# Both halves of the heads written out; x and the first weight tiles prepared in turns

## The chip, the cores and the metric

One core of one Trainium2 chip runs the whole kernel. Times are device microseconds from the start to the end of one execution; a kernel's time is the median of its runs. The five engines work side by side, each through its own queue of instructions in order, and wait for each other through semaphores: TensorE (PE, with its weight loads PEld), VectorE (DVE), ScalarE (ACT), GpSimd (POOL) and SyncE (SP), which here issues all data transfers (DMA).

## The reference, cut to what matters

One decoder layer on 256 tokens of width 2048, float32. What the change touches is the projection of x and the two mixers behind it:

```
proj = einsum('bsd,df->bsf', h, w_in)            # 2048 x 19456
q_a, k_a, v_a, q_r, k_r, v_r, g_r, gate_a, gate_b = split(proj)
q_a, k_a = rotary(q_a), rotary(k_a)              # angles from positions
# dilated window attention (3 groups x 8 heads), retention (8 heads)
merged = sigmoid(gate_a) * (o_a @ w_branch_attn) + sigmoid(gate_b) * (o_r @ w_branch_ret)
x = layer_norm(ALPHA * x + merged @ w_out)
# then a mixture of 32 experts, top 2 in a group, and a second layer_norm
```

## The kernel before, in words

The kernel keeps x transposed in SBUF, as a high part XH and a low part XL of a reduced-precision format (fp32r), 16 blocks of 128 rows by 256 tokens. The projection streams w_in in tiles of 256 x 512 floats (512 KB). There are two halves of the heads, in each 19 chunks of 512 columns (CHUNKS), in each chunk 8 tiles (TPC), so 152 tiles (TILES) a half and 304 in all. Each tile passes a ring of four buffers:

- SP loads it into RAW (load_tile, L397; it waits on lo_done until the slot is free);
- ScalarE copies it to WH, the high part (split_high, L402: it waits for the load and for tile_used);
- VectorE subtracts to WL, the low part (split_low, L408, raising lo_done);
- TensorE does twelve matmuls, WH x XH, WL x XH, WH x XL for two row blocks and two token tiles (multiply_tile, L413, raising tile_used).

Before the tiles comes a head. SP issues positions (POSI), all constants (CST, 760 KB: masks, identity, inverse frequencies, scales), x in four quarters (XN), then the weights. VectorE works out the angles of both rotations (L1026 to L1061), with one sine by ScalarE in between (L854). TensorE transposes x in eight pairs of blocks, b = 0 to 7, into the eight PSUM banks (L529 to L536), four transposes each, raising x_turned; ScalarE copies each pair to XH (L855, x_high), VectorE subtracts to XL (L1063, x_low). TensorE waits for all eight (L537).

Then every engine runs a loop `Fori(0, 2) as half` whose body holds the 152 tiles written out, so that addresses and semaphore values that depend on the half are worked out in registers. Between the tiles each engine's body has the work of the heads at tile numbers fixed by hand: read_chunk (ScalarE empties a chunk's PSUM banks), rotate, turn, att_scores, att_turn, att_values, ret_scores and so on. The last chunk of a half (a gate chunk, L882) is read by ScalarE behind the last tile, at the end of the loop's body (L930). Behind both halves come the branch projections, the output projection, the router, and 32 experts whose weights stream through twelve slots (L450, L453).

The order inside a queue is the program's order. In ScalarE's body a tile's split_high stands first, then whatever else has that tile's number.

Of the kernel before, what the change touches and what calls it, by code (L numbers as in the profile page):

```python
# [108 lines left out]


EARLY_AT = (20, 25, 30)
EARLY_SLOTS = (4, 5, 9)


KEYS = NG * P + NG * SEQ
C_MASK, C_ID = 0, KEYS
C_TRI = C_ID + P
C_INV = C_TRI + P
NI = ROT_A + ROT_R
C_QS = C_INV + NI  # L120
C_KS = C_QS + 2 * TOK * HH
C_END = C_KS + 2 * TOK * HH
R_IOTA = 0
# [9 lines left out]
def constants():  # L133

    t = np.arange(P)
    first = np.zeros((P, C_END), np.float32)
    col = 0
    for tile in range(TOK):
# [31 lines left out]
def build(nc, x, positions, w_in, w_branch_attn, w_branch_ret, w_out, ln1_scale, ln1_bias,  # L170
# [167 lines left out]
    x_landed = [sem(f"x_landed{q}") for q in range(4)]  # L338
    pos_landed, c_landed = sem("pos_landed"), sem("c_landed")
    x_turned, x_high, x_low, red_done, trig_done = (sem("x_turned"), sem("x_high"), sem("x_low"),  # L340
# [90 lines left out]
    def _(sp):  # L431
        sp.dma_start(POSI[:], positions.rearrange("b (t p) -> p (b t)", p=P),
                     allow_slow_non_contiguous=True).then_inc(pos_landed, 16)
        sp.dma_start(CST[:], consts).then_inc(c_landed, 16)
        for q in range(4):
            sp.dma_start(XN[:, :, q * CH:(q + 1) * CH], x_rows[:, :, q * CH:(q + 1) * CH]).then_inc(x_landed[q], 16)
        sp.sem_inc(lo_done, RING)
        with sp.Fori(0, 2) as half:
            for c, (_, _, col, step) in enumerate(CHUNKS):
                for i in range(TPC):  # L440
                    load_tile(sp, half * TILES + c * TPC + i, i,
                              w_in_k[:, KT * i:KT * i + KT, bass.ds(half * step + col, CH)])
        def load_slot(item, expert, c):
# [81 lines left out]
    def _(pe):  # L525
        ident = CST[:, C_ID:C_ID + P]
        pe.sem_inc(w_used, 12)
        pe.wait_ge(c_landed, 16)
        for b in range(8):  # L529
            if b % 2 == 0:  # L530
                pe.wait_ge(x_landed[b // 2], 16)
            for k in (2 * b, 2 * b + 1):
                for t in range(TOK):
                    c0 = (k % 2) * SEQ + t * P
                    mm = pe.transpose(PS[:, b, c0:c0 + P], XN[:, t, k * P:(k + 1) * P], ident)
            mm.then_inc(x_turned, 1)  # L536
        pe.wait_ge(x_low, 8)  # L537

# [310 lines left out]
    def _(act):  # L849
        act.sem_inc(tile_used, RING)  # L850
        act.sem_inc(sums_read, 1)
        act.sem_inc(turn_read, 1)
        act.wait_ge(red_done, 1)
        act.activation(TRIG[:], RED[:], ACT.Sin).then_inc(trig_done, 1)  # L854
        for b in range(8):  # L855
            act.wait_ge(x_turned, b + 1)
            act.activation(XH[:, 2 * b:2 * b + 2].rearrange("p k n -> p (k n)"), PS[:, b],
                           ACT.Copy).then_inc(x_high, 1)

        def read_chunk(half, c):  # L860
# [17 lines left out]
            elif kind == "vr":  # L878
                act.activation(VR[:, g], src, ACT.Copy).then_inc(sums_read, 1)
            else:  # L880
                dst = GT[:, bass.ds(half, 1), g // 2, :, (g % 2) * CH:(g % 2 + 1) * CH]
                act.activation(dst.rearrange("p o t n -> p (o t) n"), src, ACT.Tanh,  # L882
                               scale=0.5).then_inc(sums_read, 1)

        def read_turn(half, n, kind, a, t):
            act.wait_ge(turned, half * NT + n + 1)
            if kind == "head":
                dst = OT[:, bass.ds(half * HH + a, 1)].rearrange("p o n -> p (o n)")
                src = PS[:, TB, 0:SEQ]
# [19 lines left out]
        def ret_read(half, h):  # L909
            act.wait_ge(r_turned, half * HH + h + 1)  # L910
            act.activation(RT[:, bass.ds(half * (2 * HH) + 2 * h, 2)].rearrange("p f n -> p (f n)"), PS[:, S2],
                           ACT.Copy).then_inc(r_read, 1)
# [111 lines left out]
    def _(dve):  # L1024

        dve.wait_ge(pos_landed, 16)  # L1026
        dve.wait_ge(c_landed, 16)
        dve.tensor_copy(POSF[:], POSI[:])
        dve.memset(HALFN[:], -0.5)
        dve.drain()  # L1030
        for t in range(TOK):
            dve.tensor_scalar(ANG[:, t], CST[:, C_INV:C_INV + NI], POSF[:, t:t + 1], None, ALU.mult)
        dve.drain()

        for f, quarter in ((0, 0.25), (1, 0.0)):
            dve.tensor_scalar(TURN[:, f], ANG[:], 1.0 / (2 * math.pi), quarter, ALU.mult, ALU.add)
        dve.drain()
        whole = 1.5 * 2.0 ** 23
        dve.tensor_scalar(TURN[:], TURN[:], whole, whole, ALU.add, ALU.subtract)
        dve.drain()  # L1040

        c1 = 6.28125
        c2 = float(np.float32(math.floor((2 * math.pi - c1) * 2 ** 21) / 2 ** 21))
        c3 = 2 * math.pi - c1 - c2
        for f in range(2):
            dve.scalar_tensor_tensor(RED[:, f], TURN[:, f], -c1, ANG[:], ALU.mult, ALU.add)
        dve.drain()
        dve.scalar_tensor_tensor(RED[:], TURN[:], -c2, RED[:], ALU.mult, ALU.add)
        dve.drain()
        dve.scalar_tensor_tensor(RED[:], TURN[:], -c3, RED[:], ALU.mult, ALU.add)  # L1050
        dve.drain()
        dve.tensor_scalar(RED[:, 0], RED[:, 0], math.pi / 2, None, ALU.add)
        dve.drain()
        dve.tensor_scalar(RED[:], RED[:], 3.1415925, -3.1415925, ALU.min, ALU.max).then_inc(red_done, 1)
        dve.wait_ge(trig_done, 1)
        for cos, sin, o, n in ((COS_A, SIN_A, 0, ROT_A), (COS_R, SIN_R, ROT_A, ROT_R)):
            dve.tensor_copy(cos[:, :, 0:n], TRIG[:, 0, :, o:o + n])
            dve.tensor_copy(cos[:, :, n:2 * n], TRIG[:, 0, :, o:o + n])
            dve.tensor_scalar(sin[:, :, 0:n], TRIG[:, 1, :, o:o + n], -1.0, None, ALU.mult)
            dve.tensor_copy(sin[:, :, n:2 * n], TRIG[:, 1, :, o:o + n])  # L1060
        dve.drain()  # L1061

        for b in range(8):  # L1063
            dve.wait_ge(x_high, b + 1)
            dve.tensor_tensor(XL[:, 2 * b:2 * b + 2].rearrange("p k n -> p (k n)"), PS[:, b],
                              XH[:, 2 * b:2 * b + 2].rearrange("p k n -> p (k n)").bitcast(F32),
                              ALU.subtract).then_inc(x_low, 1)

        def rotate(half, c):
# [17 lines left out]
            if kind in ("qr", "kr"):  # L1087
                dve.drain()
                c0 = C_QS if kind == "qr" else C_KS
                sc = CST[:, bass.ds(half * (TOK * HH) + c0, TOK * HH)].rearrange("p (t h) -> p t h", t=TOK)  # L1090
                last = dve.tensor_tensor(nat, nat, sc[:, :, :, None].broadcast_to((P, TOK, HH, DH)), ALU.mult)
# [8 lines left out]
        def att_mask(half, h):  # L1100
            dve.wait_ge(scored, half * HH + h + 1)
            dve.memset(NM[:], 0.0)
            n = NG * P
# [393 lines left out]
    def _(pool):  # L1497
# [9 lines left out]

        with pool.Fori(0, 2) as half:
            for h in range(HH):
# [51 lines left out]
```

## Time and profile before

| what | time |
|---|---|
| median of 3 runs | 2268.35 us (2266.76 to 2269.12) |
| span of the profiled execution | 2267.6 us |
| first weight matmul starts | 18.9 us |
| last matmul of the first half, first of the second | 478.2, 484.9 us |
| last matmul of the second half | 943.4 us |
| experts | from about 1230 us to the end |

Of the span TensorE is busy 90%, VectorE 42%, ScalarE 26%, GpSimd 2%. The share of busy time is an average over stages with different limits; so the profile is read by stages. A row of the timeline has start, length, engine, line and operation, output and inputs, and how many instructions it merges; in brackets how long the engine had been idle before it and what ended the wait. A row of the windows view has one stretch of time with the busy time of each engine in it.

### The profile page before, as it was taken

What the parts mean: (1) busy time and instruction counts of PE and PEld (TensorE: products, weight loads), DVE (VectorE), ACT (ScalarE), POOL (GpSimd) and SP (SyncE); (2) the same over time, 40 slices, a digit from 0 to 9 for tenths busy, and PEclk for the clock granted to TensorE, in tenths of its full rate; (3) what the DMA queues carried; (4) which work ended last, traced back from release to release, by engine and by line L of the source; (5) the groups of instructions that cost most, each with busy time, mean ns of one, the idle gap of its engine ahead of it and who ended that gap; (6) DMA issues with size and microseconds to landing.
All of it is one profiled execution on the core that took longest, in us unless ns stands there. A gap on an engine that the chain in (4) does not pass through costs nothing.

```text
span 2267.6 us, 26545 instructions
## 1 busy us (share of the span) xinstructions
PE 2038.8 (90%) x9110; PEld 1262.0 (56%) x9110; DVE 957.9 (42%) x1257; ACT 592.4 (26%) x736; POOL 43.9 (2%) x59
## 2 busy tenths in 40 slices
PE   7999999989999999999797888888888888888885
PEld 6888888878888888788574333322222232222221
DVE  5454545535444545555456333323332233322335
ACT  4444444334443443443333100000000000000000
POOL 0000000000000000000000000000000000000000
PEclk9999999999999999999897999999899989898987
DMA  6555555555555545566591899999999999999995
GB/s 225 179 188 174 163 172 159 168 167 185 186 167 177 167 160 165 167 223 216 132 352 75 321 399 399 399 396 397 399 399 399 395 397 399 399 398 395 398 399 231
DMA packets 280856, 617.23 MB, mean 272 GB/s; under 512 B 31680, under 2 KB 31680, under 8 KB 263872
## 3 DMA queue, kind: packets, MB, share of 16 engines
q1 hardware_dynamic: 280768, 616.12, 75.2%
q8 instruction: 48, 0.79, 0.1%
q14 instruction: 40, 0.33, 0.1%
HBM read 613.95 MB, written 2.10 MB: 272 GB/s over the span
## 4 chain that ended last, share of the span: by engine, by line
issue 57%; PE 18%; SPq 14%; DMA 7%; DVE 3%; ACT 1%; POOLq 0%; POOL 0%; DVEq 0%
SPq L450 13%; PE PS L767 8%; PE PS L784 7%; DMA W<-in_w_expert_up_dram 7%; DVE Z L1462 2%; PE PS L757 1%; PE PS L800 1%; DVE SG L1432 1%; SPq L453 0%; ACT TG L1004 0%; ACT HT L1006 0%; PE PS L775 0%; POOL RSTD L1506 0%; SPq L446 0%; ACT ZH L984 0%
## 5 line engine op out<-in xcount | busy, mean ns | idle before, releaser
L410 DVE TENSOR_TENSOR WL<-RAW,WH 128x1024 fp32r<-128x1024 f32 x384 | 456.7, 1221 | 441.0 <-ACT WH L406 440.0
L421 PE MATMUL PS<-WH,XH 128*128 128x512 f32 x1216 | 485.6, 399 | 16.4 <-DVE WL L410 16.4
L767 PE MATMUL PS<-W,XE 128*64 128x512 f32 x1984 | 446.1, 596 | 42.3 <-DMA W<-in_w_expert_up_dram 41.9
L423 PE MATMUL PS<-WH,XL 128*128 128x512 f32 x1216 | 475.8, 391 | 0.0
L422 PE MATMUL PS<-WL,XH 128*128 128x512 f32 x1216 | 475.0, 391 | 0.0
L406 ACT ACTIVATE WH<-RAW 128x1024 fp32r<-128x1024 f32 x384 | 393.7, 1056 | 275.0 <-PE PS L423 207.2
L767 PEld LDWEIGHTS PS<-W,XE 128*64 128x64 f32 x1984 | 135.1, 137 | 348.0 <-issue 236.2
L784 PE MATMUL PS<-W,HT 128*64 128x512 f32 x1024 | 288.1, 726 | 17.6 <-ACT HT L1006 17.6
L421 PEld LDWEIGHTS PS<-WH,XH 128*128 128x128 f32 x1216 | 229.5, 189 | 66.8 <-DVE WL L410 21.8
L423 PEld LDWEIGHTS PS<-WH,XL 128*128 128x128 f32 x1216 | 229.1, 188 | 49.5
L422 PEld LDWEIGHTS PS<-WL,XH 128*128 128x128 f32 x1216 | 229.6, 189 | 45.4
L1432 DVE SCALAR_TENSOR_TENSOR SG<-TG,PS 64x512 f32<-64x512 f32 x32 | 21.7, 680 | 438.6 <-ACT TG L1004 438.6
L784 PEld LDWEIGHTS PS<-W,HT 128*64 128x64 f32 x1024 | 85.7, 168 | 197.2 <-issue 196.6
L1462 DVE TENSOR_TENSOR Z<-PS,Z 128x1024 f32<-128x1024 f32 x128 | 149.6, 1217 | 4.4 <-PE PS L800 2.6
L800 PE MATMUL PS<-YH,GS 64*128 64x512 f32 x256 | 67.4, 523 | 83.6 <-DVE Z L1462 82.8
L1004 ACT ACTIVATE TG<-PS 64x512 f32<-64x512 f32 x32 | 19.0, 593 | 446.9 <-PE PS L767 446.9
L1453 DVE SCALAR_TENSOR_TENSOR YL<-PS,WROW,YH 128x512 fp32r<-128x512 f32 x64 | 45.1, 746 | 209.5 <-ACT YH L1011 209.5
L1011 ACT ACTIVATE YH<-PS,WROW 128x512 fp32r<-128x512 f32 x64 | 40.5, 685 | 293.8 <-PE PS L784 293.8
L800 PEld LDWEIGHTS PS<-YH,GS 64*128 64x128 f32 x256 | 26.0, 200 | 140.4 <-DVE Z L1462 112.2
L421 PE MATMUL PS<-WH,MH 128*128 128x512 f32 x128 | 53.8, 420 | 17.6 <-DVE WL L410 17.6
L800 PE MATMUL PS<-YL,GS 64*128 64x512 f32 x256 | 57.4, 444 | 0.3 <-DVE YL L1453 0.3
L1006 ACT ACTIVATE HT<-PS 128x256 f32<-128x256 f32 x32 | 12.3, 384 | 167.4 <-PE PS L775 167.4
(256 smaller groups left out, 1354.2 us busy)
## 6 DMA issues: line engine op xcount, KB each, us to landing
RAW<-in_w_in_dram SPq DMA_DIRECT2D x304, 512.0 KB, 4.5
W<-in_w_expert_gate_dram SPq DMA_DIRECT2D x256, 512.0 KB, 11.4
W<-in_w_expert_up_dram SPq DMA_DIRECT2D x256, 512.0 KB, 11.6
W<-in_w_expert_down_dram SPq DMA_DIRECT2D x128, 1024.0 KB, 13.8
RAW<-in_w_branch_ret_dram SPq DMA_DIRECT2D x32, 512.0 KB, 4.8
RAW<-in_w_out_dram SPq DMA_DIRECT2D x32, 512.0 KB, 8.0
RAW<-in_w_branch_attn_dram SPq DMA_DIRECT2D x16, 512.0 KB, 5.3
XN<-in_x_dram SPq DMA_DIRECT2D x4, 512.0 KB, 7.9
```

Of the source, the lines that this page charges most:

```text
L406: act.activation(WH[:, i % RING], RAW[:, i % RING], ACT.Copy).then_inc(hi_done, 1)
L410: dve.tensor_tensor(WL[:, i % RING], RAW[:, i % RING], WH[:, i % RING].bitcast(F32), ALU.subtract).then_inc(lo_done, 1)
L421: pe.matmul(PS[:, bank + t], hs, wh, start=first and j == 0, stop=False)
L422: pe.matmul(PS[:, bank + t], hs, wl, start=False, stop=False)
L423: mm = pe.matmul(PS[:, bank + t], ls, wh, start=False, stop=end)
L450: sp.dma_start(slot[:, m], src[:, bass.ds(expert, 1), KT * c:KT * c + KT, :] .rearrange("p e k h -> p (e k) h")).then_inc(w_landed[c], 16)
L767: mm = pe.matmul(PS[m * ROWS:(m + 1) * ROWS, 0], rows[:, k, 0:ROWS], slot[:, m, j], start=k == 0, stop=k == KD - 1)
L784: mm = pe.matmul(PS[m * ROWS:(m + 1) * ROWS, 2 + n], HT[:, b], W[:, 8 + b, col:col + CH], start=b == 0, stop=b == KH - 1)
L800: mm = pe.matmul(PS[:, 4 + 2 * n + m], GS[m * ROWS:(m + 1) * ROWS, t * P:(t + 1) * P], y[m * ROWS:(m + 1) * ROWS, n * CH:(n + 1) * CH], st ...
L1432: dve.scalar_tensor_tensor(SG[0:ROWS], TG[0:ROWS], 1.0, PS[0:ROWS, 0], ALU.add, ALU.mult)
L1453: dve.scalar_tensor_tensor(YL[:, n * CH:(n + 1) * CH], PS[:, 2 + n], WROW[:, 0:1], YH[:, n * CH:(n + 1) * CH].bitcast(F32), ALU.mult, ALU. ...
L1462: dve.tensor_tensor(z, PS[:, 4 + 2 * n:6 + 2 * n], z, ALU.add).then_inc(added, 1)
```

## The change

It does five things.

- The loop over the two halves is written out on all five engines: `half` is a number of the program, not a register.
- The constants are ordered anew (identity and frequencies first, the masks last) and loaded in two pieces: columns up to C_FIRST (106 KB) first of all, the rest behind tile 5, with a semaphore of its own (m_landed) that the attention mask waits for.
- SP issues the first constants, x's first quarter, weight tiles 0 and 1, x's second quarter, tile 2, third quarter, tile 3, fourth quarter, positions, then the other tiles.
- Pairs 0 and 1 of x are transposed and split before the tiles. Pair p + 2 is transposed by TensorE behind tile p (p = 0 to 5), copied to XH by ScalarE behind the split of tile p, and subtracted to XL by VectorE behind the low split of tile p. TensorE waits before tile p for x_low of pair p. Six PSUM banks (2 to 7) are used for it.
- VectorE's angles are cut into three parts behind tiles 2, 3 and 4, the sine stands on ScalarE behind tile 5, the tables of sine and cosine on VectorE behind tile 6.

The diff, cut to its core:

```
 @block.sync
+        def load_x(q):
             sp.dma_start(XN[:, :, q * CH:(q + 1) * CH], ...).then_inc(x_landed[q], 16)
         sp.sem_inc(lo_done, RING)
-        with sp.Fori(0, 2) as half:
+        sp.dma_start(CST[:, 0:C_FIRST], consts[:, 0:C_FIRST]).then_inc(c_landed, 16)
+        load_x(0)
+        for half in range(2):
             for c, (_, _, col, step) in enumerate(CHUNKS):
                 for i in range(TPC):
                     load_tile(sp, half * TILES + c * TPC + i, i, ...)
+                    if half == 0 and c == 0:
+                        if i in (1, 2, 3):
+                            load_x(i)
+                        if i == 3:
+                            sp.dma_start(POSI[:], ...).then_inc(pos_landed, 16)
+                        if i == 5:
+                            sp.dma_start(CST[:, C_FIRST:C_END], ...).then_inc(m_landed, 16)
...
 @block.tensor
-        for b in range(8):
+        def turn_x(b):
             if b % 2 == 0:
                 pe.wait_ge(x_landed[b // 2], 16)
+            if b >= X_BANKS:
+                pe.wait_ge(x_low, b - X_BANKS + 1)
             for k in (2 * b, 2 * b + 1):
                 for t in range(TOK):
-                    mm = pe.transpose(PS[:, b, c0:c0 + P], XN[...], ident)
+                    mm = pe.transpose(PS[:, 2 + b % X_BANKS, c0:c0 + P], XN[...], ident)
             mm.then_inc(x_turned, 1)
-        pe.wait_ge(x_low, 8)
+        turn_x(0)
+        turn_x(1)
...
-        with pe.Fori(0, 2) as half:
+        for half in range(2):
             for p in range(TILES):
...
+                if half == 0 and p < TPC:
+                    pe.wait_ge(x_low, p + 1)
                 mm = multiply_tile(pe, half * TILES + p, p, XH, XL, ...)
+                if half == 0 and p + 2 < TPC:
+                    turn_x(p + 2)
...
 @block.scalar
-        act.wait_ge(red_done, 1)
-        act.activation(TRIG[:], RED[:], ACT.Sin).then_inc(trig_done, 1)
-        for b in range(8):
+        def high_x(b):
             act.wait_ge(x_turned, b + 1)
             act.activation(XH[...], PS[...], ACT.Copy).then_inc(x_high, 1)
+        high_x(0)
+        high_x(1)
...
-        with act.Fori(0, 2) as half:
+        for half in range(2):
             for p in range(TILES):
                 split_high(act, half * TILES + p, p, half * (TILES // RING))
+                if half == 0 and p + 2 < TPC:
+                    high_x(p + 2)
+                if half == 0 and p == TRIG_AT:
+                    act.wait_ge(red_done, 1)
+                    act.activation(TRIG[:], RED[:], ACT.Sin).then_inc(trig_done, 1)
...
 @block.vector
+        dve.wait_ge(c_landed, 16)
+        low_x(0)
+        low_x(1)
...
-        with dve.Fori(0, 2) as half:
+        for half in range(2):
             for p in range(TILES):
                 split_low(dve, half * TILES + p, p)
+                if half == 0 and p + 2 < TPC:
+                    low_x(p + 2)
+                if half == 0 and p in ANGLES_AT:
+                    angles(ANGLES_AT.index(p))
+                if half == 0 and p == TABLES_AT:
+                    tables()
```

`X_BANKS` is 6, `ANGLES_AT` is (2, 3, 4), `TRIG_AT` is 5, `TABLES_AT` is 6. GpSimd's loop over the halves is written out in the same way.

## Rows read from the trace of the kernel before

**Rows 1.** Busy time by stretch: PE, PEld, DVE, ACT, POOL; granted clock, DMA share, GB/s.

```profile
20.00:478.00 458.00, 455.38 (x2107) 377.06 (x2105) 219.94 (x266) 189.87 (x213) 3.56 (x8) 1.00 0.54 175
478.00:485.00 7.00, 0.22 (x2) 0.07 (x1) 1.34 (x2) 4.74 (x5) 0.00 (x0) 0.75 0.02 5
485.00:943.00 458.00, 455.36 (x2108) 377.25 (x2108) 220.96 (x267) 190.87 (x214) 3.56 (x8) 1.00 0.53 175
...
1400.00:2200.00 800.00, 677.92 (x2954) 228.80 (x2951) 252.13 (x330) 56.70 (x101) 27.38 (x26) 0.91 1.04 398
```

**Rows 2.** Waits of SP's queue: total us, times, longest.

```profile
SPq L400 <- DVE WL L410: 906.6, 370, 13.0
```

**Rows 3.** Timeline of the head, 0 to 40 us.

```profile
5.99 0.17 DVE L1028 CAST POSF<-POSI 128x2 f32<-128x2 int32 x1 [5.99 <-DMA CST<-in_first_dram]
...
7.24 0.33 DVE L1039 TENSOR_SCALAR TURN<-TURN 128x320 f32<-128x320 f32 x1
...
7.29 1.09 PE L535 MATMUL PS<-CST,XN 128*128 128x128 f32 x4 [7.29 <-DMA XN<-in_x_dram]
...
8.84 0.49 DVE L1050 SCALAR_TENSOR_TENSOR RED<-TURN,RED 128x320 f32<-128x320 f32 x1
...
10.09 0.47 ACT L854 ACTIVATE TRIG<-RED 128x320 f32<-128x320 f32 x1 [7.83 <-DVE RED L1054]
10.47 2.74 ACT L857 ACTIVATE XH<-PS 128x512 fp32r<-128x512 f32 x5
...
11.64 0.69 DVE L1065 TENSOR_TENSOR XL<-PS,XH 128x512 fp32r<-128x512 f32 x1
...
15.26 1.28 ACT L406 ACT_TABLE_LOAD   x1
...
18.92 0.80 PE L421 MATMUL PS<-WH,XH 128*128 128x512 f32 x1 [4.36 <-DVE WL L410]
...
24.14 0.39 PE L421 MATMUL PS<-WH,XH 128*128 128x512 f32 x1
...
37.76 0.39 PE L421 MATMUL PS<-WH,XH 128*128 128x512 f32 x1
```

**Rows 4.** Timeline near 467 us: a turn, its copy by ScalarE, the next split.

```profile
466.65 0.60 PE L611 MATMUL PS<-CST,RN 128*128 128x128 f32 x4
...
467.00 0.48 PE L421 MATMUL PS<-WH,XH 128*128 128x512 f32 x1
...
467.39 0.60 ACT L911 ACTIVATE RT<-PS 128x512 f32 x1 [4.97 <-PE PS L611]
...
467.88 2.00 ACT L406 ACTIVATE WH<-RAW 128x1024 fp32r<-128x1024 f32 x2
...
468.96 1.22 DVE L410 TENSOR_TENSOR WL<-RAW,WH 128x1024 fp32r<-128x1024 f32 x1 [4.54 <-ACT WH L406]
```

**Rows 5.** Timeline of the turn between the halves.

```profile
478.29 1.02 ACT L882 ACTIVATE GT<-PS 128x1024 f32 x1 [8.41 <-PE PS L423]
481.27 1.28 ACT L406 ACT_TABLE_LOAD   x1 [1.96 <-issue]
482.57 3.90 ACT L406 ACTIVATE WH<-RAW 128x1024 fp32r<-128x1024 f32 x4
...
484.94 0.79 PE L421 MATMUL PS<-WH,XH 128*128 128x512 f32 x1 [6.78 <-DVE WL L410]
```

**Rows 6.** An expert's end: a timeline row of PE, and a stretch shortly behind it.

```profile
1294.74 0.50 PE L800 MATMUL PS<-YH,GS 64*128 64x512 f32 x2 [2.31 <-DVE Z L1462]
...
1298.00:1299.00 1.00, 1.00 (x4) 0.24 (x2) 0.75 (x4) 0.00 (x0) 0.00 (x0) 0.50 1.05 387
```

**Rows 7.** Stretches in which the granted clock came back, head and turn.

```profile
24.00:26.00 2.00, 2.00 (x10) 1.64 (x10) 0.56 (x1) 1.06 (x1) 0.00 (x0) 0.99 0.96 342
...
488.00:490.00 2.00, 2.00 (x9) 1.59 (x8) 0.28 (x1) 0.47 (x1) 0.00 (x0) 0.93 0.89 268
```

**Rows 8.** DMA of the weight tiles, from issue to landing.

```profile
DMA to landing us min/median/max: 3.4/4.6/11.3
```

More of the change, by code:

```diff
@@ L108 @@
 T4 = T3 + OUT
+X_BANKS = 6
+ANGLES_AT, TRIG_AT, TABLES_AT = (2, 3, 4), 5, 6
 EARLY_AT = (20, 25, 30)
@@ L115 @@
 KEYS = NG * P + NG * SEQ
-C_MASK, C_ID = 0, KEYS
-C_TRI = C_ID + P
-C_INV = C_TRI + P
+C_ID = 0
+C_INV = C_ID + P
 NI = ROT_A + ROT_R
-C_QS = C_INV + NI
+C_FIRST = C_INV + NI
+C_TRI = C_FIRST
+C_QS = C_TRI + P
 C_KS = C_QS + 2 * TOK * HH
-C_END = C_KS + 2 * TOK * HH
+C_MASK = C_KS + 2 * TOK * HH
+C_END = C_MASK + KEYS
 R_IOTA = 0
@@ L136, in constants @@
     first = np.zeros((P, C_END), np.float32)
-    col = 0
+    col = C_MASK
     for tile in range(TOK):
@@ L338, in build @@
     x_landed = [sem(f"x_landed{q}") for q in range(4)]
-    pos_landed, c_landed = sem("pos_landed"), sem("c_landed")
+    pos_landed, c_landed, m_landed = sem("pos_landed"), sem("c_landed"), sem("m_landed")
     x_turned, x_high, x_low, red_done, trig_done = (sem("x_turned"), sem("x_high"), sem("x_low"),
@@ L431, in _ @@
     def _(sp):
[L432 to L435, printed above, removed]
+        def load_x(q):
             sp.dma_start(XN[:, :, q * CH:(q + 1) * CH], x_rows[:, :, q * CH:(q + 1) * CH]).then_inc(x_landed[q], 16)
         sp.sem_inc(lo_done, RING)
-        with sp.Fori(0, 2) as half:
+        sp.dma_start(CST[:, 0:C_FIRST], consts[:, 0:C_FIRST]).then_inc(c_landed, 16)
+        load_x(0)
+        for half in range(2):
             for c, (_, _, col, step) in enumerate(CHUNKS):
@@ L441, in _ @@
                     load_tile(sp, half * TILES + c * TPC + i, i,
-                              w_in_k[:, KT * i:KT * i + KT, bass.ds(half * step + col, CH)])
+                              w_in_k[:, KT * i:KT * i + KT, half * step + col:half * step + col + CH])
+                    if half == 0 and c == 0:
+                        if i in (1, 2, 3):
+                            load_x(i)
+                        if i == 3:
+                            sp.dma_start(POSI[:], positions.rearrange("b (t p) -> p (b t)", p=P),
+                                         allow_slow_non_contiguous=True).then_inc(pos_landed, 16)
+                        if i == 5:
+                            sp.dma_start(CST[:, C_FIRST:C_END], consts[:, C_FIRST:C_END]).then_inc(m_landed, 16)
         def load_slot(item, expert, c):
@@ L534, in _ @@
                     c0 = (k % 2) * SEQ + t * P
-                    mm = pe.transpose(PS[:, b, c0:c0 + P], XN[:, t, k * P:(k + 1) * P], ident)
+                    mm = pe.transpose(PS[:, 2 + b % X_BANKS, c0:c0 + P], XN[:, t, k * P:(k + 1) * P], ident)
             mm.then_inc(x_turned, 1)
-        pe.wait_ge(x_low, 8)
+        turn_x(0)
+        turn_x(1)
         def chunk_read(half, c):
@@ L852, in _ @@
         act.sem_inc(turn_read, 1)
-        act.wait_ge(red_done, 1)
-        act.activation(TRIG[:], RED[:], ACT.Sin).then_inc(trig_done, 1)
-        for b in range(8):
+        def high_x(b):
             act.wait_ge(x_turned, b + 1)
-            act.activation(XH[:, 2 * b:2 * b + 2].rearrange("p k n -> p (k n)"), PS[:, b],
+            act.activation(XH[:, 2 * b:2 * b + 2].rearrange("p k n -> p (k n)"), PS[:, 2 + b % X_BANKS],
                            ACT.Copy).then_inc(x_high, 1)
+        high_x(0)
+        high_x(1)
         def read_chunk(half, c):
@@ L880, in read_chunk @@
             else:
-                dst = GT[:, bass.ds(half, 1), g // 2, :, (g % 2) * CH:(g % 2 + 1) * CH]
+                dst = GT[:, half:half + 1, g // 2, :, (g % 2) * CH:(g % 2 + 1) * CH]
                 act.activation(dst.rearrange("p o t n -> p (o t) n"), src, ACT.Tanh,
@@ L887, in read_turn @@
             if kind == "head":
-                dst = OT[:, bass.ds(half * HH + a, 1)].rearrange("p o n -> p (o n)")
+                dst = OT[:, half * HH + a:half * HH + a + 1].rearrange("p o n -> p (o n)")
                 src = PS[:, TB, 0:SEQ]
@@ L910, in ret_read @@
             act.wait_ge(r_turned, half * HH + h + 1)
-            act.activation(RT[:, bass.ds(half * (2 * HH) + 2 * h, 2)].rearrange("p f n -> p (f n)"), PS[:, S2],
+            act.activation(RT[:, half * 2 * HH + 2 * h:half * 2 * HH + 2 * h + 2].rearrange("p f n -> p (f n)"), PS[:, S2],
                            ACT.Copy).then_inc(r_read, 1)
-        with act.Fori(0, 2) as half:
+        for half in range(2):
             for p in range(TILES):
                 split_high(act, half * TILES + p, p, half * (TILES // RING))
+                if half == 0 and p + 2 < TPC:
[3 more added lines that the diff above has]
+                    act.activation(TRIG[:], RED[:], ACT.Sin).then_inc(trig_done, 1)
                 for n, (q, kind, a, t) in enumerate(TURNS):
@@ L1024, in _ @@
     def _(dve):
[L1026 to L1060, printed above, removed]
@@ L1061, in _, with angles @@
-        dve.drain()
-        for b in range(8):
+        def angles(part):
+            if part == 0:
+                dve.wait_ge(pos_landed, 16)
+                dve.tensor_copy(POSF[:], POSI[:])
+                dve.memset(HALFN[:], -0.5)
+                dve.drain()
+                for t in range(TOK):
+                    dve.tensor_scalar(ANG[:, t], CST[:, C_INV:C_INV + NI], POSF[:, t:t + 1], None, ALU.mult)
+                dve.drain()
+                for f, quarter in ((0, 0.25), (1, 0.0)):
+                    dve.tensor_scalar(TURN[:, f], ANG[:], 1.0 / (2 * math.pi), quarter, ALU.mult, ALU.add)
+            c1 = 6.28125
+            c2 = float(np.float32(math.floor((2 * math.pi - c1) * 2 ** 21) / 2 ** 21))
+            c3 = 2 * math.pi - c1 - c2
+            if part == 1:
+                whole = 1.5 * 2.0 ** 23
+                dve.tensor_scalar(TURN[:], TURN[:], whole, whole, ALU.add, ALU.subtract)
+                dve.drain()
+                for f in range(2):
+                    dve.scalar_tensor_tensor(RED[:, f], TURN[:, f], -c1, ANG[:], ALU.mult, ALU.add)
+                dve.drain()
+                dve.scalar_tensor_tensor(RED[:], TURN[:], -c2, RED[:], ALU.mult, ALU.add)
+            if part == 2:
+                dve.scalar_tensor_tensor(RED[:], TURN[:], -c3, RED[:], ALU.mult, ALU.add)
+                dve.drain()
+                dve.tensor_scalar(RED[:, 0], RED[:, 0], math.pi / 2, None, ALU.add)
+                dve.drain()
+                dve.tensor_scalar(RED[:], RED[:], 3.1415925, -3.1415925, ALU.min, ALU.max).then_inc(red_done, 1)
+            dve.drain()
@@ new lines, in tables @@
+        def tables():
+            dve.wait_ge(trig_done, 1)
+            for cos, sin, o, n in ((COS_A, SIN_A, 0, ROT_A), (COS_R, SIN_R, ROT_A, ROT_R)):
+                dve.tensor_copy(cos[:, :, 0:n], TRIG[:, 0, :, o:o + n])
+                dve.tensor_copy(cos[:, :, n:2 * n], TRIG[:, 0, :, o:o + n])
+                dve.tensor_scalar(sin[:, :, 0:n], TRIG[:, 1, :, o:o + n], -1.0, None, ALU.mult)
+                dve.tensor_copy(sin[:, :, n:2 * n], TRIG[:, 1, :, o:o + n])
+            dve.drain()
@@ L1064, in _, with low_x @@
+        def low_x(b):
             dve.wait_ge(x_high, b + 1)
-            dve.tensor_tensor(XL[:, 2 * b:2 * b + 2].rearrange("p k n -> p (k n)"), PS[:, b],
+            dve.tensor_tensor(XL[:, 2 * b:2 * b + 2].rearrange("p k n -> p (k n)"), PS[:, 2 + b % X_BANKS],
                               XH[:, 2 * b:2 * b + 2].rearrange("p k n -> p (k n)").bitcast(F32),
                               ALU.subtract).then_inc(x_low, 1)
+        dve.wait_ge(c_landed, 16)
+        low_x(0)
+        low_x(1)
@@ L1089, in rotate @@
                 c0 = C_QS if kind == "qr" else C_KS
-                sc = CST[:, bass.ds(half * (TOK * HH) + c0, TOK * HH)].rearrange("p (t h) -> p t h", t=TOK)
+                sc = CST[:, half * TOK * HH + c0:half * TOK * HH + c0 + TOK * HH].rearrange("p (t h) -> p t h", t=TOK)
                 last = dve.tensor_tensor(nat, nat, sc[:, :, :, None].broadcast_to((P, TOK, HH, DH)), ALU.mult)
@@ L1101, in att_mask @@
             dve.wait_ge(scored, half * HH + h + 1)
+            dve.wait_ge(m_landed, 16)
             dve.memset(NM[:], 0.0)
@@ L1506, in rstd @@
             pool.tensor_tensor(dst, tmp, half_neg, ALU.pow).then_inc(done, 1)
-        with pool.Fori(0, 2) as half:
+        for half in range(2):
             for h in range(HH):
```

## The prediction

> **What bounds the kernel now.** I read the stages first [rows 1]. In the projection stage TensorE is busy 455.4 of 458 us in the first half of the heads and again in the second, at the full granted clock, while DMA is half used: there TensorE is the bound, and a microsecond by which its first weight tile starts later, or by which it stands still, is a microsecond of the whole. The expert stage behind it moves 398 GB/s with the DMA full; its loads can't make up for a late start, because its ring of slots is only filled once the output projection runs. So I price the head (0 to some 40 us) and the turn between the halves (478 to 485), and nothing else moves the end. Then the queues: SP waits 907 us in total for slots of the ring [rows 2], so its shorter issues are worth nothing.
>
> Next the head [rows 3]: x is turned, then split, then four weight tiles are split ahead, and only then does the first weight matmul start, at 18.92 us. From there TensorE is never short: it does 12 matmuls a tile, 5.2 us for the first one (slow clock), 2.72 us from 24.14 on, so the seventh tile (index 6) starts at 37.76 us. The delay at that tile is my measure.
>
> **The change, part 1: the first eight tiles become a chain.** This is the step that decides, and it is read from the order of the queues in the diff. On ScalarE the order is split_high(p), high_x(p+2), split_high(p+1). high_x(p+2) waits for x_turned, which TensorE raises in turn_x(p+2), behind the twelve matmuls of tile p. ScalarE takes its queue in order, so the split of tile p+1 stands behind a wait for the end of tile p's matmuls, although its weights have landed. Before, four tiles were split ahead; now, for tiles 1 to 6, none is. Each of the six steps is then a sum of things that used to overlap:
> - Matmuls of one tile: 5.3 us at the slow clock (18.92 to 24.14, where the clock had just risen [rows 3]; I add 0.07 for the last slot), 2.72 at the fast one.
> - Four transposes behind them: 1.09 us slow [rows 3] or 0.60 fast [rows 4]. The four at 7.29 us are slow ones: they take nearly twice those at 466.65, whatever the clock column says before its first record.
> - The chain from there. [rows 4] shows the same sequence: transposes end at 467.25, ScalarE's copy starts at 467.39, WH at 467.88. From the start of WH over WL to TensorE's first matmul it is 2.37 us, 482.57 to 484.94 [rows 5]. That is 0.14 + 0.49 + 2.37 = 3.00 us in which TensorE has nothing to do.
> So a step is 9.38 us at the slow clock and 6.32 at the fast one, in place of 2.72.
>
> **Which clock?** The head's own wait (4.36 us ahead of 18.92 [rows 3]) and the turn (6.78 [rows 5]) let it fall. A shorter gap does too: in the expert stage TensorE idles 2.31 us, then works with small pauses, and by 1298 the granted clock is 0.50 [rows 6]. A gap of 3.00 in every step is longer. Back up it comes late: at 24.04 and at 488.28 (the share of each stretch at the full level [rows 7]), 5.1 and 3.3 us after the work began. A step's work lasts 6.4 us, so the return falls near its end or into the gap. I take the slow step less 0.5 us; the bounds are 0 and 1.5 (return after 3.3 us in each step, and the remaining 3 us done in half the time).
>
> **Start of the chain.** Tile 0 needs x's first quarter and one weight tile instead of all of both. With a 106 KB piece of the constants ahead of it instead of 760 KB, the quarter is issued near 1.4 us and lands after 3.4 us at best [rows 8], say at 5.0 (upper end 7.29, where it lands now). Eight transposes take 1.94 to 6.94; ScalarE's copy 0.14 + 0.60; the split of tile 0 1.06 and 1.23: 10.0 us. The tile itself, issued near 2.2, is due at 6.8 by the median landing; at the longest, 11.3, the start would be 16.1, which I don't expect with less queued ahead. I take 10.0, with 9.8 and 12.3 for the range.
>
> **The angles** move between the steps, on VectorE. Before, they lay in the shadow of x's landing. Their parts last 1.25, 1.60 and 1.25 us (5.99 to 7.24 to 8.84 to 10.09 [rows 3]). In a step VectorE has low_x done 0.60 + 0.69 = 1.29 us after ScalarE's copy began (its length from [rows 4], low_x's from [rows 3]) and is wanted for WL at 1.57 (467.39 to 468.96), so 0.28 of each part is covered and 3.3 us in all is not. The sine costs ScalarE 0.38 (10.09 to 10.47) in the step of tile 5. The tables, about 1 us, stand behind the split of tile 6, whose matmuls cover them. Together 3.6 us. Whether the sine brings a table load of 1.28 us with it can't be seen before; the x copies right behind it ran without one, the load came at the loop's top (15.26), and I take 0, with 1.3 as upper end. The Trainium skill (page "ScalarE: Activation LUTs", section "What ACT_TABLE_LOAD costs") puts a switch at about 2.66 us, half of it a drain behind the load. In this trace WH starts 1.30 us after the load did (481.27 to 482.57 [rows 5]), so no drain shows; by the page the upper end would be 2.7.
>
> **Sum of the head.** 10.0 + 6 x 9.38 - 6 x 0.5 + 3.6 = 66.9 us for the start of tile 6. From there four tiles can be ahead again, but the clock is still slow for the time that the return takes: 3.3 to 5.1 us at half speed, 2.1 lost. 66.9 + 2.1 - 37.8 = **+31.2 us**.
>
> **Part 2: the turn between the halves.** [rows 5]: the last gate chunk is read from 478.29 to 479.31, then ScalarE stands 1.96 us (the jump back), loads a table for 1.28, and only then splits; TensorE restarts at 484.94, 2.37 after WH began. Written out, jump and load are gone and the split follows at once: 479.31 + 2.37 = 481.7, **-3.2 us**. What is late next is the split itself, since the read of the last chunk still stands ahead of it. The clock: the gap shrinks from 6.78 to 3.5 us, still longer than the 2.31 that sufficed elsewhere, so I leave its loss (3.3 us at half speed, 1.7 lost) as it is; it could vanish or rise by 0.9, giving -4.9 to -2.3. The table load must now stand ahead of the first exponential; there ScalarE idles for VectorE, and it costs nothing unless it comes behind that wait: 0 to 1.3 us, taken as 0.
>
> **Edits with one answer, all nothing.** Constant waits and addresses instead of register ones: TensorE's queue runs ahead of its array, SP waits anyway. Positions are issued behind x and land long before the angles of step 2 (near 28 us). The 654 KB of masks go out behind tile 5, ahead of tile 6, whose weights aren't wanted for 30 us more; in the overlapped rival below they would be felt by at most their own 1.6 us (654 KB at some 400 GB/s). The extra wait for the masks stands ahead of a VectorE instruction in the first attention head, some 200 us after they land. Longer code: the first half ran straight through its code once, as both will now, and was as busy as the second [rows 1]; nothing.
>
> **Sum.** +31.2 - 3.2 = +28.0. The profiled span is 2267.6 and the median of the runs 2268.35, 0.75 above it, which I take as constant: 2267.6 + 28.0 + 0.75 = **2296.4 us**.
>
> **Rivals.**
> 1. *The same chain at the full clock.* Six steps of 6.32: 10.0 + 37.9 + 3.6 = 51.5; less 37.8 and 3.2, **+10.5 us, 2278.9**. Against it: 2.31 us of idleness was enough for a fall, and the first transposes are slow. For it: a step's work is more than twice its gap. The Trainium skill (page "TensorE: Matmul & The Clock Gate", section "HAM oscillation — how this bites in real kernels") tells of a kernel that starts each tile slow because a tile's matmuls are shorter than the wait behind them; here they are longer, so by that rule this rival would hold. The trace so far speaks the other way. Chance 0.08.
> 2. *Turns that overlap (faster).* If something lets ScalarE split tile p+1 while TensorE still works on tile p, the change does what its order of words suggests: TensorE starts at 10.0 and goes through with four transposes (0.35 us of its time, 466.65 to 467.00) between tiles. 10.0 + 2.1 + 6 x 3.07 = 30.5; less 37.8 and 3.2, **-10.5 us, 2257.9**. It decides at one point: WH of tile 1 begins before tile 0's last matmul. For it: weights and x land in time for it (0.5 MB each 1.3 us). Against it: the order of the waits in one queue. Chance 0.05.
> 3. *More than the chain*: landing near the upper end (+2.3 or more), table loads in both places, no return of the clock: 2303 and above. Chance 0.07.
>
> **How the numbers follow.** My forecast has 0.80. Its own range: 0.5 to 1.5 us of clock given back per step (-6), -1.7 at the turn, against +3.0 (no return), +2.3 (landing), +2.6 (loads), +0.9; not all together: 2288 to 2303. The range of 8 in 10 widens by a little on the side of rival 1, where a part of the steps may run fast: 2286 to 2304. The measurement tells about 0.2% (4.5 us) from nothing. Faster 0.05 (rival 2), within 0.2% 0.01, slower 0.94.
>
> **What would show it.** Right: in the first 70 us a gap of about 3 us ahead of each of tiles 1 to 6, ended by VectorE's WL, whose WH stood behind an x copy released by the transposes; the granted clock at 0.50 for most of it; tile 6 near 67 us; at the turn no table load and a gap of about 3.5 us. Wrong: WH of tile 1 ahead of tile 0's end; a clock of 1.00 through the steps (rival 1); x's first quarter landing near 7 us; or a stall that I don't have in the second half.

## The result, and the profile after

| kernel | median | against before |
|---|---|---|
| before | 2268.3 us (2266.76 to 2269.12) | |
| changed | 2299.15 us (2296.32 to 2299.73) | 1.0135, interval 1.0121 to 1.0150 |

The changed kernel is slower by 30.9 us, 1.35%; 2296.4 was forecast, with 2286 to 2304 as range. The profiled span is 2297.5 us against 2267.6.

The loss is made in the first 70 us. The timeline of the changed kernel shows one step of the chain whole, from tile 0's first matmul on (start, length, engine, line and operation; in brackets the idle time before and what ended it):

```profile
10.84 0.76 PE L430 MATMUL PS<-WH,XH 128*128 128x512 f32 x1 [2.98 <-DVE WL L419]
...
15.68 0.60 PE L555 MATMUL PS<-CST,XN 128*128 128x128 f32 x4
16.31 0.60 ACT L882 ACTIVATE XH<-PS 128x512 fp32r<-128x512 f32 x1 [6.88 <-PE PS L555]
16.81 1.05 ACT L415 ACTIVATE WH<-RAW 128x1024 fp32r<-128x1024 f32 x1
...
17.89 1.22 DVE L419 TENSOR_TENSOR WL<-RAW,WH 128x1024 fp32r<-128x1024 f32 x1 [0.26 <-ACT WH L415]
19.26 0.77 PE L430 MATMUL PS<-WH,XH 128*128 128x512 f32 x1 [2.98 <-DVE WL L419]
```

TensorE ends tile 0 and turns pair 2 of x; only then ScalarE copies it, and only behind that copy does it split tile 1, though the tile's weights had landed before (the tile was issued by 2.8 us, and none of the first eight tiles took more than 9.7 us to land): ScalarE had stood idle for 6.88 us. TensorE's next matmul comes 2.98 us after its last transpose. It is the sequence of [rows 4], now with nothing beside it. The first matmuls of tiles 2 to 6 in the same view:

```profile
28.53 0.53 PE L430 MATMUL PS<-WH,XH 128*128 128x512 f32 x1 [2.98 <-DVE WL L419]
...
37.43 0.77 PE L430 MATMUL PS<-WH,XH 128*128 128x512 f32 x1 [3.87 <-DVE WL L419]
...
47.44 0.77 PE L430 MATMUL PS<-WH,XH 128*128 128x512 f32 x1 [4.25 <-DVE WL L419]
...
57.24 0.77 PE L430 MATMUL PS<-WH,XH 128*128 128x512 f32 x1 [3.94 <-DVE WL L419]
...
68.09 0.76 PE L430 MATMUL PS<-WH,XH 128*128 128x512 f32 x1 [4.77 <-DVE WL L419]
```

Before, tile 6 started at 37.76 [rows 3]. The six gaps add up to 22.8 us. The waits view of 15 to 68 us (who waited for whom; total us, times, longest) has the loop in two rows, ScalarE waiting for the transposes and TensorE for the split (five of its six waits; the sixth ends at 68.09):

```profile
ACT XH L882 <- PE PS L555: 46.2, 6, 8.6
...
PE PS L430 <- DVE WL L419: 18.0, 5, 4.2
```

The windows view from tile 0's first matmul to tile 6's (columns as in [rows 1]) says what the rest is:

```profile
10.84:68.09 57.25, 34.46 (x97) 26.00 (x97) 14.79 (x28) 12.41 (x16) 0.00 (x0) 0.72 0.27 90
```

Of 57.25 us TensorE works 34.46, at a mean granted clock of 0.72. Six tiles with their transposes take 6 x (2.72 + 0.60) = 19.9 us at the full clock. So the stretch is 19.9 us of work, 14.5 us more because the clock is low, and 22.8 us of gaps. At half speed 14.5 us more means some 29 us of slow work (an estimate from these figures), most of the 34.46. In stretches of 5 us the clock is seen to go up and down with the steps. The first stretch shows that the column must not be read at the very start: it says 1.00, but ten matmuls take 4.16 us there, 0.42 each, where the fast ones take 0.23. So 0.72 is still a little too high.

```profile
10.00:15.00 5.00, 4.16 (x10) 3.32 (x11) 0.69 (x1) 0.00 (x0) 0.00 (x0) 1.00 1.06 384
...
35.00:40.00 5.00, 2.57 (x6) 2.12 (x7) 2.05 (x5) 0.14 (x1) 0.00 (x0) 0.56 0.32 90
40.00:45.00 5.00, 3.19 (x11) 2.26 (x10) 1.06 (x3) 1.54 (x2) 0.00 (x0) 0.75 0.04 15
45.00:50.00 5.00, 2.56 (x6) 2.11 (x7) 2.14 (x4) 0.00 (x0) 0.00 (x0) 0.59 0.27 88
50.00:55.00 5.00, 3.31 (x11) 2.28 (x10) 1.03 (x2) 1.54 (x2) 0.00 (x0) 0.73 0.04 17
```

The turn between the halves gains what [rows 5] promised:

```profile
510.85 1.02 ACT L910 ACTIVATE GT<-PS 128x1024 f32<-128x1024 f32 x1 [8.42 <-PE PS L432]
511.77 3.88 ACT L415 ACTIVATE WH<-RAW 128x1024 fp32r<-128x1024 f32 x4
...
514.22 0.77 PE L430 MATMUL PS<-WH,XH 128*128 128x512 f32 x1 [3.41 <-DVE WL L419]
```

Jump and table load are gone; from the read of the last chunk to the next matmul it is 3.37 us instead of 6.65, so 3.28 less.

The delay, followed through both traces by the start of the same instruction:

| instruction | before | changed | later by |
|---|---|---|---|
| tile 0, first matmul | 18.92 | 10.84 | -8.1 |
| tile 6, first matmul | 37.76 | 68.09 | +30.3 |
| tile 8, first matmul | 43.20 | 76.03 | +32.8 |
| first half's last chunk, read | 478.29 | 510.85 | +32.6 |
| second half, first matmul | 484.94 | 514.22 | +29.3 |
| second half's last chunk, read | 943.5 | 973.8 | +30.3 |
| end of the span | 2267.6 | 2297.5 | +29.9 |

### The profile page after: what moved, and what is told of

Its sections match the earlier page's. It is cut to its first block, busy times and chain, and to the rows that moved or that the text cites. A ratio compares the mean times of both kernels' runs of the same rounds, so it can differ in the third digit from the quotient of the medians.

```text
span 2297.5 us, 24738 instructions
## 1 busy us (share of the span) xinstructions
PE 2052.1 (89%) x9110; PEld 1270.6 (55%) x9110; DVE 958.5 (42%) x1257; ACT 591.7 (26%) x736; POOL 44.1 (2%) x59
## 4 chain that ended last, share of the span: by engine, by line
issue 58%; PE 17%; SPq 13%; DMA 7%; DVE 3%; ACT 1%; POOL 0%; DVEq 0%; POOLq 0%
SPq L467 12%; PE PS L793 8%; PE PS L810 7%; DMA W<-in_w_expert_up_dram 7%; DVE Z L1510 2%; PE PS L826 1%; PE PS L783 1%; DVE SG L1480 1%; ACT TG L1037 0%; SPq L470 0%; ACT HT L1039 0%; PE PS L801 0%; POOL RSTD L1554 0%; ACT ZH L1017 0%; POOLq L1553 0%
## 5 line engine op out<-in xcount | busy, mean ns | idle before, releaser
L430 PE MATMUL PS<-WH,XH 128*128 128x512 f32 x1216 | 492.1, 405 | 34.0 <-DVE WL L419 34.0
L432 PE MATMUL PS<-WH,XL 128*128 128x512 f32 x1216 | 481.4, 396 | 0.0
L431 PE MATMUL PS<-WL,XH 128*128 128x512 f32 x1216 | 481.0, 396 | 0.0
```

The lines of the kernel that those rows point to most:

```text
L430: pe.matmul(PS[:, bank + t], hs, wh, start=first and j == 0, stop=False)
L431: pe.matmul(PS[:, bank + t], hs, wl, start=False, stop=False)
L432: mm = pe.matmul(PS[:, bank + t], ls, wh, start=False, stop=end)
```

## The experiments

The theory: ScalarE's copy of x stands in its queue between two splits and waits for TensorE, which closes a loop; the slow clock makes it dearer. The rivals are that the loss lies in x landing among the weights, in longer code, or in the angles, and that the clock doesn't matter.

**Copies two tiles later.**

```
                 split_high(act, half * TILES + p, p, half * (TILES // RING))
-                if half == 0 and p + 2 < TPC:
-                    high_x(p + 2)
+                if half == 0 and 2 <= p < TPC:
+                    high_x(p)
```

and the same for low_x on VectorE.

> The changed kernel with one thing moved: ScalarE's copy of x pair p (and VectorE's subtraction) stands behind the split of tile p instead of behind the split of tile p-2; nothing else differs. Theory (the chain through ScalarE's queue costs the time): the split of tile p+1 no longer stands behind a wait for tile p's matmuls, so the gaps of 3 to 4.8 us ahead of tiles 1 to 6 go. Tile 0 starts at 10.8 as in the changed kernel, some 2.1 us are lost to the slow clock once, six tiles with their transposes take 6 x 3.07: tile 6 near 31.4 instead of 68.1, the whole near 2260 us (before: 2268.3, changed: 2299). Rival (the loss lies elsewhere: x landing in turns with the weights, longer code, the angles on VectorE): tile 6 stays beyond 55, the whole above 2285 us.

Measured: 2262.87 us, 0.9972 of before (0.9961 to 0.9984). Tiles 0, 1, 2 and 6 in its timeline:

```profile
11.88 0.77 PE L430 MATMUL PS<-WH,XH 128*128 128x512 f32 x1 [2.98 <-DVE WL L419]
...
17.36 0.48 PE L430 MATMUL PS<-WH,XH 128*128 128x512 f32 x1
...
20.56 0.48 PE L430 MATMUL PS<-WH,XH 128*128 128x512 f32 x1
...
33.37 0.48 PE L430 MATMUL PS<-WH,XH 128*128 128x512 f32 x1
```

No row from tile 1 on has an idle time; a step is 3.20 us. Two places in the queues of ScalarE and VectorE, moved together, are worth 36 us, and the rivals fall: x lands among the weights here too, the code is as long, the angles stand where they stood (behind tiles 2 to 4, with a step of 3.20 all the same). Tile 6 came 2.0 us later than I expected: 1.0 because x's first quarter landed at 6.96 instead of 5.92, most of the rest because a step is 3.20, not 3.07. The last chunk of the second half is read at 935.4, 8.1 us before the kernel before's; the end is 6.5 us before. Between them lie the other stages, which take 1323 to 1326 us in the nine traces without any edit in them; that much of a difference between two spans says nothing about the change.

**Written out only.** The kernel before with `for half in range(2)` on all five engines and constants in place of registers.

> The kernel before with only the two halves written out on all five engines; its head is as it was. Theory: jump and table load at the turn between the halves go, 3.3 us; the granted clock there comes back up to 1 us later or earlier; the head is unchanged, first weight matmul at 18.9. 2265 us (2264 to 2267). Rival (longer code is fetched late): pauses of an engine that waits for nothing show in the second half, 2270 us or more.

Measured: 2263.24 us, 0.9978 of before (0.9969 to 0.9987). ScalarE's first splits, tiles 0 and 6, and the turn:

```profile
14.80 3.89 ACT L406 ACTIVATE WH<-RAW 128x1024 fp32r<-128x1024 f32 x4
...
17.93 0.77 PE L421 MATMUL PS<-WH,XH 128*128 128x512 f32 x1 [3.70 <-DVE WL L410]
...
37.09 0.39 PE L421 MATMUL PS<-WH,XH 128*128 128x512 f32 x1
...
477.33 1.02 ACT L882 ACTIVATE GT<-PS 128x1024 f32<-128x1024 f32 x1 [8.42 <-PE PS L423]
478.25 3.88 ACT L406 ACTIVATE WH<-RAW 128x1024 fp32r<-128x1024 f32 x4
...
480.70 0.47 PE L421 MATMUL PS<-WH,XH 128*128 128x512 f32 x1 [3.41 <-DVE WL L410]
```

The turn takes 3.37 us as in the changed kernel. The head is not unchanged, as I had expected it to be: the first weight matmul starts at 17.93 instead of 18.92, and tile 6 comes 0.7 us earlier, although x's first quarter landed 0.4 us later (7.72 against 7.29). The table load that stood at the loop's top in the head too (15.26 in [rows 3]) is gone: the splits start at 14.80, right behind the copies. So the loop cost its load twice, once in each half. The longer code brings no pause: the waits view of the second half puts 15.1 us in four VectorE waits down to nothing that the profile shows, and 15.2 in the same four in the kernel before. The median lies a little lower than I expected (2264 to 2267); the interval, 2.9 to 7.0 us under before, holds the 3.3 us of the turn, with and without the head's 0.7 to 1.0. Taken alone this part of the change is a gain, so the rest costs the whole loss and some 5 us more by the medians.

**Angles late.**

```
-ANGLES_AT, TRIG_AT, TABLES_AT = (2, 3, 4), 5, 6
+ANGLES_AT, TRIG_AT, TABLES_AT = (6, 7, 8), 8, 9
```

> The changed kernel with the angles behind tiles 6, 7 and 8, the sine behind tile 8, the tables behind tile 9. Theory: the six steps lose what the angles and the sine with its table load add to their gaps, 0.9 + 1.3 + 1.0 + 1.8 = 5.0 us; all six gaps are then 2.98; 2294 us. Rival (the angles are covered, the longer gaps have another cause): 2299 as before.

Measured: 2290.17 us, 9.0 under the changed kernel's median. Tiles 0 to 6, and the window from tile 0 to tile 6:

```profile
11.32 0.77 PE L430 MATMUL PS<-WH,XH 128*128 128x512 f32 x1 [2.98 <-DVE WL L419]
...
20.37 0.73 PE L430 MATMUL PS<-WH,XH 128*128 128x512 f32 x1 [2.98 <-DVE WL L419]
...
28.38 0.47 PE L430 MATMUL PS<-WH,XH 128*128 128x512 f32 x1 [2.98 <-DVE WL L419]
...
34.80 0.77 PE L430 MATMUL PS<-WH,XH 128*128 128x512 f32 x1 [2.98 <-DVE WL L419]
...
44.05 0.54 PE L430 MATMUL PS<-WH,XH 128*128 128x512 f32 x1 [2.98 <-DVE WL L419]
...
52.04 0.77 PE L430 MATMUL PS<-WH,XH 128*128 128x512 f32 x1 [2.98 <-DVE WL L419]
...
61.21 0.62 PE L430 MATMUL PS<-WH,XH 128*128 128x512 f32 x1 [2.98 <-DVE WL L419]
```

```profile
11.32:61.21 49.89, 31.99 (x97) 24.38 (x97) 11.57 (x14) 10.65 (x14) 0.00 (x0) 0.79 0.30 101
```

All six gaps are 2.98, as expected, 4.9 us less in sum. The gain is larger than that because the same work ran at the slow clock for less of its time: it takes 31.99 us instead of 34.46, so tile 0 to tile 6 takes 7.4 us less. Whether the shorter gaps did that, or chance, isn't shown: with all gaps equal the steps here differ by up to 2.8 us. My 5.0 counted the gaps alone. Tile 8 starts 7.7 us earlier than in the changed kernel (68.34 against 76.03); of the 9.0 us between the medians 1.3 lie behind it, in the turn, the other stages and between the runs.

**Filler transposes.** TensorE, behind each of the six turns:

```
                 if half == 0 and p + 2 < TPC:
                     turn_x(p + 2)
+                    for n in range(26):
+                        pe.transpose(PS[:, 2 + p % X_BANKS, ...], XN[...], ident)
```

> The changed kernel with 26 extra transposes behind each of the six turns of x, whose results nobody reads: TensorE works on through most of the gap. Theory (nearly half of the loss is the slow clock): the first step gets longer by about 2 to 3 us, then the granted clock stays at 1.00 and a step takes 6.3 us plus the angles; tile 6 near 58 instead of 68, the whole near 2289 us although work is added. Rival (the clock doesn't matter here, only the waits): steps stay at 9 us or more, 2299 us or above.

Measured: 2288.04 us, 11.1 under the changed kernel although work was added. Tiles 1, 4 and 6, and the window from tile 1 to tile 6:

```profile
20.07 0.47 PE L431 MATMUL PS<-WH,XH 128*128 128x512 f32 x1
...
41.44 0.47 PE L431 MATMUL PS<-WH,XH 128*128 128x512 f32 x1 [1.41 <-DVE WL L420]
...
57.04 0.47 PE L431 MATMUL PS<-WH,XH 128*128 128x512 f32 x1 [1.93 <-DVE WL L420]
```

```profile
20.00:57.04 37.04, 31.35 (x210) 27.57 (x211) 12.89 (x26) 10.88 (x14) 0.00 (x0) 1.00 0.29 90
```

The clock stays at 1.00 and tile 6 starts at 57.0 (58 expected). The first step got longer by 0.9 us (10.78 to 20.07, against 10.84 to 19.26), not by 2 to 3. The chain is as long as ever: from ScalarE's copy of x to the next tile's first matmul it is 2.95 us here (23.53 to 26.48) and in the changed kernel (16.31 to 19.26). The gaps are filled, not closed. So the clock's share is shown by itself, at least 11 us of the loss.

**Turn first, on TensorE.** The other end of the loop: turn_x(p + 2) stands ahead of multiply_tile of tile p.

```
+                if half == 0 and p + 2 < TPC:
+                    turn_x(p + 2)
                 mm = multiply_tile(pe, half * TILES + p, p, XH, XL, ...)
-                if half == 0 and p + 2 < TPC:
-                    turn_x(p + 2)
```

> The changed kernel with one thing moved on TensorE instead: the transposes of x pair p+2 stand ahead of the matmuls of tile p, not behind them; ScalarE's and VectorE's order is the changed kernel's. Theory (the chain is closed by both queues together, and cutting it at either end opens it): ScalarE's copy and the next split run beside the matmuls of tile p; the gaps shrink to what a split with the angles takes beyond a tile's matmuls, at most 1 us each; tile 6 at 31 to 36, 2259 to 2266 us. Rival (only the place of ScalarE's copy counts): tile 6 beyond 55, 2285 us or more.

Measured: 2264.06 us, 0.9981 of before (0.9971 to 0.9990). The transposes of pair 2, then tiles 3 and 6:

```profile
10.57 1.08 PE L555 MATMUL PS<-CST,XN 128*128 128x128 f32 x4 [2.04 <-DMA XN<-in_x_dram]
...
24.32 0.50 PE L430 MATMUL PS<-WH,XH 128*128 128x512 f32 x1 [0.57 <-DVE WL L419]
...
36.13 0.47 PE L430 MATMUL PS<-WH,XH 128*128 128x512 f32 x1 [1.44 <-DVE WL L419]
```

ScalarE's queue is that of the changed kernel, and the loss is gone all the same. The loop needs both queues, ScalarE's and TensorE's; VectorE's place was not moved by itself. Only what a split and the angles take beyond a tile's matmuls still shows as gaps: 0.57 ahead of tile 3, 0.27 ahead of tile 5, and 1.44 ahead of tile 6, behind the sine with its table load. The last is more than the 1 us expected, and tile 6 lies just beyond the 31 to 36. This order has a price of its own at the start: the transposes of pair 2 now stand ahead of tile 0 and wait 2.04 us for x's second quarter.

**Copies one tile later**, between the changed kernel and the first experiment: high_x(p + 1) behind split_high of tile p, from tile 1 on.

> As the first experiment, but the copy of x pair p+1 stands behind the split of tile p, one tile later than in the changed kernel and one earlier than there. Theory: a split of the next tile now waits for the matmuls of the tile before last; copy, split and low split take 3.0 us behind the transposes while TensorE works 3.07 on the next tile, so tiles 1 and 2 come without a gap and tiles 3 to 6 wait only for what the angles and the sine add, 0.9 to 1.8 us each, 5 us in all at most: tile 6 at 33 to 39, 2263 to 2269 us. Rival (half the cure gives half the gain): tile 6 near 50, 2281 us.

Measured: 2264.87 us, 0.9983 of before (0.9974 to 0.9992). Tiles 3 and 6:

```profile
24.26 0.47 PE L430 MATMUL PS<-WH,XH 128*128 128x512 f32 x1 [0.61 <-DVE WL L419]
...
36.08 0.47 PE L430 MATMUL PS<-WH,XH 128*128 128x512 f32 x1 [0.98 <-DVE WL L419]
```

The gain is not spread over the places in the queue. One tile of lead hides the 3 us chain under a tile's work of about the same length; only the angles show, as gaps of 0.19 to 0.61 us ahead of tiles 3 to 5, and the sine with its table load, 0.98 ahead of tile 6.

**Copies two later, and no gap at the turn.** On top of the first experiment the second half uses the PSUM banks in the other order, and the first half's last chunk is read behind the split of the second half's third tile:

```
-                mm = multiply_tile(..., 2 * (c % 2), i == 0, i == TPC - 1)
+                mm = multiply_tile(..., 2 * ((half * NC + c) % 2), i == 0, i == TPC - 1)
...
+                if half and p == LAG:
+                    read_chunk(0, NC - 1)
...
-            read_chunk(half, NC - 1)
+            if half:
+                read_chunk(half, NC - 1)
```

with TensorE's waits at chunks 0 and 1 of the second half moved along.

> The kernel with the copies two tiles later (as the first experiment), and besides at the turn between the halves: the second half uses the PSUM banks in the other order and the last chunk of the first half is read behind the split of the second half's third tile, so that TensorE needn't wait for either. Theory: the gap of 3.4 us at the turn goes, and with it the fall of the clock there, worth 0.5 to 2.5 us: 3.9 to 5.9 us under the first experiment's 2262.9, so 2257 to 2259 us, about 10 us under the kernel before. Rival (the read behind the third tile delays the following splits by as much): 2262 us as the first experiment.

Measured: **2255.38 us, 0.9939 of before (0.9926 to 0.9953)**, the fastest kernel here, 43.8 us under the changed one and below the 2257 to 2259 expected. The window about the turn:

```profile
460.00:490.00 30.00, 30.00 (x136) 24.85 (x135) 13.60 (x12) 12.95 (x13) 0.00 (x0) 1.00 0.71 222
```

TensorE works through all of it at the full clock. The second half's last chunk is read at 930.5, 4.9 us before the first experiment's, within the 3.9 to 5.9 expected (5.3 if counted from tile 6, which starts 0.3 later here). The medians differ by 7.5: 1.1 us more lie in the stages behind, within their scatter, and 1.5 because the profiled execution took 2256.89 us, that much above its median. So the gain that is shown is the 5 us, not the 7.5.

## Why the prediction was right, and what was mis-sized

- **The chain**, its place and its cause: right. The step was put at 3.00 us without work plus the work; the gap is 2.98 where nothing else adds to it (0.03 to the copy, 0.50 to the split, 2.45 to the matmul, where 0.14, 0.49 and 2.37 were taken). Both ways of cutting the loop remove it, and nothing else was touched there.
- **The clock**: right in kind. The slow clock was to cost 6 x (6.4 - 3.3) - 3.0 = 15.4 us over the six steps; it cost 14.5. The 0.5 us that was to be given back per step came out as 0.65 on average: the work of the six steps took 5.44, 6.29, 5.03, 5.76, 5.87 and 6.08 us, where 6.39 is all slow. Rival 1 (full clock, 2278.9) fell with the granted clock of 0.72; the filler experiment, where the clock holds from tile 1 on, lies between (2288.04). The Trainium skill (page "TensorE: Matmul & The Clock Gate", section "HAM oscillation — how this bites in real kernels") tells of a tile's work that is shorter than the wait behind it. The converse that the prediction drew from it for rival 1 did not hold: here the work of a step was longer than the wait (34.46 / 6 = 5.7 us against 3.0 to 4.8), and the clock still went down again between the steps. One reading under this step was weaker than the prediction made it: a gap of 2.31 us was said to have been enough for the clock to fall at an expert's end. The stretches between the two rows of [rows 6], below, have it at 1.00 until 1297; it falls only with the second of two further pauses, of 0.40 and 0.56 us. That a gap of 3 us lowers the clock each time was therefore argued from less than it seemed. Here it held often enough; with the angles late the tile behind one of six such gaps ran fast from end to end.

```profile
1296.00:1297.00 1.00, 0.84 (x8) 0.57 (x8) 1.00 (x2) 0.12 (x1) 0.00 (x0) 1.00 1.07 393
1297.00:1298.00 1.00, 0.60 (x2) 0.30 (x4) 1.00 (x1) 0.26 (x1) 0.00 (x0) 0.61 1.04 383
```

- **Start of the chain**: 10.0 forecast, 10.84 measured. x's first quarter, issued at 1.29, landed at 5.92, not at 5.0.
- **Angles and sine**: 3.6 us forecast in the gaps, 4.9 measured. The angles were right (0.89 + 1.27 + 0.96 = 3.1 against 3.3). The sine's step was off: I took its table load as nothing, with 1.3 us as upper end, and the upper end came. Its rows in the timeline, and below them the first exponential's load:

```profile
63.97 1.28 ACT L949 ACT_TABLE_LOAD   x1
65.27 0.47 ACT L949 ACTIVATE TRIG<-RED 128x320 f32<-128x320 f32 x1
...
237.28 1.28 ACT L927 ACT_TABLE_LOAD   x1
```

- **The way out of the head**: 2.1 us lost to the clock behind tile 6 were forecast, 2.5 measured (30.3 to 32.8).
- **The turn**: -3.2 forecast, -3.28 measured; the clock came back later there and took 1.0 us again (29.3 to 30.3), just beyond the 0.9 that was allowed for. It is back at full only within the stretch below, some 6 us behind the first matmul, where it took 3.3 before ([rows 7]). The gap alone doesn't set that: behind the same 3.41 us in the kernel that is only written out the first matmul still ran fast (0.47 us, against 0.77 here).

```profile
520.00:522.00 2.00, 2.00 (x10) 1.62 (x9) 1.13 (x1) 0.84 (x1) 0.00 (x0) 0.92 0.71 272
```

- **The first exponential's table load**: nothing forecast, nothing lost. It came at 237.28, while ScalarE had nothing else to do: the exponential starts at 243.47.
- **Longer code, constants, later masks and positions**: nothing was forecast. For the longer code the kernel that is only written out shows it; the others were not taken apart, but the first experiment has all of them and none costs it anything that shows.
- **Rival 2 (overlap)**: its point of decision was whether WH of tile 1 begins before tile 0's last matmul. It begins at 16.81, behind it. Where experiments made it so, the rival's price held roughly: 2262.9 against 2257.9. Tile 6 starts 2.9 us behind the rival's 30.5 (33.37), and at the second half's last chunk 2.4 of that is left; the rest lies behind the projection stage and between the runs.

The +1.2 us at tile 6 is the sum of larger misses that partly cancel, +0.8 for the start, +1.3 for the angles and the sine, -0.9 for the clock; that much of the agreement is luck. The misses, +1.2 at tile 6, +0.4 behind it and +0.9 at the turn, add up to 2.5 us; at the end of the second half the delay is 30.3 us where 28.0 was forecast, 2.3 more, and within the first half 0.2 to 0.3 had gone back (32.8 to 32.6).

## What to carry to other kernels

Interleaving preparation with a pipeline is priced by the order inside each queue, not by the order in which the work is needed: write down, for each engine, what stands between two instructions of the pipeline and whom it waits for, and look for a loop through two queues. A copy that waits for the consumer must stand at least one stage behind the pipeline's own next step; moving it by one tile was worth 34 us here. A second tile brought tile 6 forward by another 2.7 us (36.08 to 33.37), which the medians of the two kernels don't tell from nothing, since their intervals overlap. A gap on TensorE costs twice where the clock falls, so sum the gaps and the slow work apart.

## What the runs showed of the hardware that was not expected

- Equal gaps gave unequal steps. With all gaps at 2.98 us (angles late) the steps from tile 0 on took 9.05, 8.01, 6.42, 9.25, 7.99 and 9.17 us: the same instructions, from wholly slow work to wholly fast, by when the clock came back. The tile from 28.38 to 34.80 ran fast from its first matmul on (0.47 us): behind that gap the clock had not fallen. A step's price under such gaps is an average, not a constant.
- A table load is placed where it wasn't before. The copies of x, which ran on the sine's set in the kernel before, opened with another set here, loaded for them at 0.97, and the sine brought a load of its own, 1.28 us, with the sine starting right behind it.
- DMA of equal size landed differently from run to run at the start: x's first quarter at 5.92 in the changed kernel and 5.85, 6.17, 6.40, 6.58, 6.73 and 6.96 us in the experiments that load it in the same order. About 1 us of the start of these seven kernels is such scatter.
